# Attention values as matmul weights on two column halves, probabilities transposed through a scaled diagonal

## What was changed

Values become the weights (64 columns) and the transposed probabilities the moving operand (128 columns); heads 2p and 2p+1 write the two halves of 64 partitions of one PSUM area, so the result comes out transposed already. The two transposes of `y` columns 0 to 255 and VectorE's division go away. Instead VectorE makes, for each head, a diagonal of one over the row sums (`over_sum`), and the transpose of the probabilities becomes a plain matmul with that diagonal as the moving operand. Heads of a pair are turned one after the other before their values are multiplied, and the logits of head 2 move from slot 3 to slot 4. For the sample tile the transposed result is copied to `yaS`.

```diff
@@ -198,17 +198,20 @@
 
 def logit_slot(t):
 
-    return [0, 1, 3, 5] if t < NPT else [0, 0, 2, 2]
+    return [0, 1, 4, 5] if t < NPT else [0, 0, 2, 2]
 
 
 def prob_slot(t, h, v):
 
-    return 2 * h + 1 + v if t < NPT else h + 1
-
-
-def ya_slot(t):
-
-    return 9 if t < NPT else 6
+    return ([1, 3, 6, 7] if v == 0 else [4, 5, 8, 9])[h] if t < NPT else h + 1
+
+
+def group_at(t, h, v):
+
+    return groups_before(t) + 2 * (len(block_groups(t)) * (h // 2) + v) + h % 2
+
+
+YA_SLOT = 6
 
 
 def bank_uses(t):
@@ -300,6 +303,8 @@
         y = sb("y", [128, D])
         yT = sb("yT", [128, KD, 128])
         whole, split = [lm[:], yT.rearrange("p k n -> p (k n)")], [rel[:, 0, :], rel[:, 1, :]]
+        over_sum = lambda n, h: y[0:n, 128 * (h % 2):128 * (h % 2) + n]
+        yaS = y[:, SMP:SMP + 2 * SMP].rearrange("p (k n) -> p k n", k=2)
         probs = lambda t, h: (whole if t < NPT else split)[h % 2]
         idx8 = sb("idx8", [128, 8], U32)
         slots_i = sb("slots_i", [128, NT, 2], I32)
@@ -836,10 +841,10 @@
                 def spread(h, v):
 
                     b0, nb = groups[v]
-                    g = gb + len(groups) * h + v
+                    g = group_at(t, h, v)
                     act.wait_ge(S("pT_ps"), g + 1)
                     if g >= 2:
-                        act.wait_ge(S("pv_done"), g - 1)
+                        act.wait_ge(S("pv_done"), g // 2)
                     full = [b for b in range(b0, b0 + nb) if K - 128 * b >= 128]
                     if full:
                         last = copy(pT[:, g % 2, 0:len(full), 0:n], h4(TA, 128, n)[:, 0:len(full)])
@@ -856,11 +861,15 @@
                     if s < 10:
                         for h, v in [(h, v) for h in range(H) for v in range(len(groups)) if prob_slot(t, h, v) == s]:
                             spread(h, v)
+                    if t == NPT and s == YA_SLOT:
+                        act.wait_ge(S("pv_done"), groups_before(t + 1) // 2)
+                        copy(yaS[:], h4(MA, 128, n)[:, 0:2]).then_inc(S("ya_saved"), 1)
                     for g in (0, 1) if s == 10 else ():
                         act.wait_ge(S("yT_ps"), 2 * t + g + 1)
                         if t:
                             act.wait_ge(S("parts_ps"), 4 * t)
-                        copy(yT[:, 4 * g:4 * g + 4, 0:n], h4((TA, MA)[g], 128, n)).then_inc(S("yT_ready"), 1)
+                        k0 = 2 if g == 0 and t == NPT else 0
+                        copy(yT[:, 4 * g + k0:4 * g + 4, 0:n], h4((MA, TA)[g], 128, n)[:, k0:4]).then_inc(S("yT_ready"), 1)
                     if s == 13:
                         act.wait_ge(S("ln1_scale"), t + 1)
                         A.activation(x1[0:n], x1[0:n], ACT.Identity, bias=sm(n, NB1), scale=sm(n, RSTD1)).then_inc(S("x1_normed"), 1)
@@ -1073,6 +1082,11 @@
                 n, K = tokens(t), keys(t)
                 ng = len(block_groups(t))
                 for s in attend_slots(t):
+                    for h in [h for h in range(H) if logit_slot(t)[h] == s - 1]:
+
+                        dve.wait_ge(S("probs_ready"), H * t + h + 1)
+                        step(V.reciprocal(sm(n, AINV + h), sm(n, ASUM + h)))
+                        TS(over_sum(n, h), ident[0:n, 0:n], sm(n, AINV + h), None, ALU.mult).then_inc(S("over_ready"), 1)
                     for h in [h for h in range(H) if logit_slot(t)[h] == s]:
                         dve.wait_ge(S("logits_ps"), H * t + h + 1)
                         if 0 < t < NPT and h == 0:
@@ -1084,20 +1098,12 @@
                             dve.wait_ge(S("route_ps"), t)
                         if h >= 2:
 
-                            dve.wait_ge(S("pT_ps"), groups_before(t) + ng * (h - 1))
+                            dve.wait_ge(S("pT_ps"), group_at(t, h - 2, ng - 1) + 1)
                         if t == 0 and h == 0:
                             dve.wait_ge(S("p_ps"), 2)
                         step(V.tensor_tensor_reduce(probs(t, h)[0:n, 0:K], logit_bank(t, h)[0:n, 0:K], score[0:n, t % 2, 0:K], 1.0, -3.0e38,
                                                     ALU.add, ALU.max, sm(n, AMAX + h)))
                         TS(sm(n, ANEG + h), sm(n, AMAX + h), -HA ** -0.5, None, ALU.mult).then_inc(S("lm_ready"), 1)
-                    if s == ya_slot(t):
-                        if t == NPT:
-                            dve.wait_ge(S("yT_ps"), 2 * t)
-                        dve.wait_ge(S("probs_ready"), H * (t + 1))
-                        step(V.reciprocal(sm(n, AINV, H), sm(n, ASUM, H)))
-                        dve.wait_ge(S("pv_done"), groups_before(t + 1))
-                        TT(y[0:n, 0:WA].rearrange("p (h d) -> p h d", h=H), MA[0:n, 0:WA].rearrange("p (h d) -> p h d", h=H),
-                           sm(n, AINV, H).unsqueeze(2).to_broadcast([n, H, HA]), ALU.mult).then_inc(S("ya_ready"), 1)
                     if s == 13:
                         dve.wait_ge(S("x0_back"), 16 * (t + 1))
                         for q in range(QS) if t == NPT else ():
@@ -1431,22 +1437,23 @@
 
                 def turn(h, v):
                     b0, nb = groups[v]
-                    g = gb + len(groups) * h + v
+                    g = group_at(t, h, v)
                     if v == 0:
-                        pe.wait_ge(S("probs_ready"), H * t + h + 1)
+                        pe.wait_ge(S("over_ready"), H * t + h + 1)
                     if g:
                         pe.wait_ge(S("pT_ready"), g)
                     if g == gb and t:
                         pe.wait_ge(S("x1T_ready" if t < NPT else "yT_ready"), 2 * t)
                     for b in range(b0, b0 + nb):
                         kb = min(128, K - 128 * b)
-                        last = tr(TA[0:kb, 128 * (b - b0):128 * (b - b0) + n], probs(t, h)[0:n, 128 * b:128 * b + kb])
+                        last = mmul(TA[0:kb, 128 * (b - b0):128 * (b - b0) + n], probs(t, h)[0:n, 128 * b:128 * b + kb], over_sum(n, h),
+                                    start=True, stop=True)
                     last.then_inc(S("pT_ps"), 1)
 
-                def values(h, v):
+                def values(p, v):
                     b0, nb = groups[v]
-                    g = gb + len(groups) * h + v
-                    pe.wait_ge(S("pT_ready"), g + 1)
+                    g = group_at(t, 2 * p, v)
+                    pe.wait_ge(S("pT_ready"), g + 2)
                     if g == gb and t == NPT:
                         pe.wait_ge(S("yT_ready"), 2 * t)
                     elif g == gb and t:
@@ -1454,8 +1461,10 @@
                     for b in range(b0, b0 + nb):
                         kb = min(128, K - 128 * b)
                         vv = va[0:kb, b, :] if t < NPT else (vc[0:kb, b, :] if b < 2 else va[0:kb, t, :])
-                        last = mmul(MA[0:n, HA * h:HA * h + HA], pT[0:kb, g % 2, b - b0, 0:n], vv[:, HA * h:HA * h + HA],
-                                    start=(b == 0), stop=(128 * b + kb == K))
+                        for h in (2 * p, 2 * p + 1):
+                            r = HA * (h % 2)
+                            last = mmul(MA[r:r + HA, 128 * p:128 * p + n], vv[:, HA * h:HA * h + HA], pT[0:kb, h % 2, b - b0, 0:n],
+                                        start=(b == 0), stop=(128 * b + kb == K))
                     last.then_inc(S("pv_done"), 1)
 
                 for s in attend_slots(t):
@@ -1463,10 +1472,10 @@
                         if s and logit_slot(t)[h] == s:
                             logits(h)
                     if s < 11:
-                        for h in range(H):
+                        for p in range(2):
                             for v in range(len(groups)):
-                                if prob_slot(t, h, v) + 1 == s:
-                                    values(h, v)
+                                if prob_slot(t, 2 * p + 1, v) + 1 == s:
+                                    values(p, v)
                         for h in range(H):
                             for v in range(len(groups)):
                                 if prob_slot(t, h, v) == s:
@@ -1475,16 +1484,18 @@
                         if s == 0 and logit_slot(t)[h] == 0:
                             logits(h)
                     if s == 10:
-                        pe.wait_ge(S("ya_ready"), t + 1)
                         pe.wait_ge(S("yb_ready"), t + 1)
                         pe.wait_ge(S("yc_ready"), t + 1)
                         pe.wait_ge(S("pT_ready"), groups_before(t + 1))
                         if t == NPT:
                             pe.wait_ge(S("x1T_ready"), 2 * t)
-                        four(y[0:n], n, 0).then_inc(S("yT_ps"), 1)
-                        four(y[0:n], n, 1).then_inc(S("yT_ps"), 1)
+                        for k in range(2, KD):
+                            last = tr((MA, TA)[k // 4][:, 128 * (k % 4):128 * (k % 4) + n], y[0:n, 128 * k:128 * k + 128])
+                            if k % 4 == 3:
+                                last.then_inc(S("yT_ps"), 1)
```

(7 more changed lines are left out.)

## The computation

```python
def _dsa_attend(q, qi, wi, qpos, k, v, ki, topk):
    ...
    logits = jnp.einsum('bthd,btjhd->bthj', q.astype(F32), kg) * HD_A ** -0.5
    logits = jnp.where(valid[:, :, None, :], logits, -jnp.inf)
    p = jax.nn.softmax(logits, axis=-1)
    return jnp.einsum('bthj,btjhd->bthd', p, vg)
...
    y = jnp.concatenate([ya.reshape(B, T, W_A), yb, yc], axis=-1) @ w_out.astype(F32)
```

## Baseline

| | before |
|---|---|
| median time | 1314.08 us |
| profiled execution: its time, its span | 1311.34 us, 1309.6 us |
| busy TensorE matmul (PE), weight load (PEld) | 1122.2 us (86%), 744.3 us (57%) |
| busy VectorE (DVE), ScalarE (ACT) | 663.3 us (51%), 404.7 us (31%) |
| mean granted clock of TensorE | 0.893 |
| L1429, logits: PE busy, and idle just before it, ended by DVE L1092 | 51.0 us, 36.6 us |
| L1457, values: PE busy, and idle just before it | 48.1 us, 10.2 us |

### Its profile

How to read it: one execution, slowest core, us unless ns; L and a number is a source line. 1 busy time by engine, 2 the same in 40 slices (tenths; PEclk the granted TensorE clock), 3 DMA queues, 4 the chain that set the end, 5 groups by cost and what they waited for, 6 DMA issues and landing times. The chain is left out here.

```text
span 1309.6 us, 16607 instructions
## 1 busy us (share of the span) xinstructions
PE 1122.2 (86%) x6003; PEld 744.3 (57%) x6003; DVE 663.3 (51%) x1922; ACT 404.7 (31%) x867; POOL 413.3 (32%) x444
## 2 busy tenths in 40 slices
PE   5799799999999999899799968949960899999950
PEld 2466465565575565475466547526530777788730
DVE  1013322776776877877888888885343000000006
ACT  1143342431531532442253244124210222212216
POOL 7112204405315406405511640221033233333216
PEclk9899899999999899899889978855765899999985
DMA  9986863762763553463436425340010999999845
GB/s 277 300 274 182 299 221 97 238 193 85 237 195 112 188 176 98 164 178 116 147 117 194 133 95 166 97 137 17 17 51 11 268 324 324 316 310 310 228 96 210
DMA packets 151653, 235.62 MB, mean 180 GB/s; under 512 B 22731, under 2 KB 125042, under 8 KB 151442
## 3 DMA queue, kind: packets, MB, share of 16 engines
q1 hardware_dynamic: 139266, 203.08, 48.8%
q0 software_dynamic: 10544, 31.06, 9.5%
q10 hardware_dynamic: 1760, 0.40, 0.1%
HBM read 206.97 MB, written 31.74 MB: 182 GB/s over the span
## 5 line engine op out<-in xcount | busy, mean ns | idle before, releaser
L1364 PE MATMUL bank_pair<-win,xT 128*128 128x384 f32 (+3 forms) x1024 | 390.1, 531 | 14.5 <-DMA win<-in_w_in 13.3
L1364 PEld LDWEIGHTS bank_pair<-win,xT 128*128 128x128 f32 x1024 | 195.6, 198 | 158.0 <-issue 70.5
L1019 DVE TENSOR_SCALAR_CACHE_REDUCE mark<-score,found 128x512 uint16<-128x512 f32 (+4 forms) x155 | 156.3, 1008 | 3.2
L1497 PE MATMUL bank_pair<-w_out,yT 128*128 128x512 f32 x256 | 115.2, 603 | 0.0
L658 POOL TENSOR_TENSOR small<-small,pexp 128x4 f32<-128x4 f32 (+1 forms) x9 | 9.4, 1045 | 289.7 <-DVE small L1259 289.7
L1497 PEld LDWEIGHTS bank_pair<-w_out,yT 128*128 128x128 f32 x256 | 48.5, 193 | 61.8 <-issue 60.4
L1429 PE MATMUL bank_pair<-kT,qT 64*128 64x512 f32 (+3 forms) x96 | 51.0, 648 | 36.6 <-DVE small L1092 36.6
L1870 DVE TENSOR_TENSOR hT<-gate,bank_pair 128x160 f32<-128x160 f32 x32 | 10.3, 321 | 128.3 <-ACT gate L1828 128.3
L689 POOL TENSOR_SCALAR rel<-rel,zw 128x512 f32<-128x512 f32 (+4 forms) x33 | 48.1, 1458 | 41.6 <-ACT rel L812 39.5
L1771 POOL DMA_INDIRECT xg<-x_rows,id_h x32 | 29.3, 915 | 100.5 <-PE bank_pair L1890 93.7
L1457 PEld LDWEIGHTS bank_pair<-va,pT 128*128 128x128 f32 (+1 forms) x296 | 45.0, 219 | 26.6 <-ACT pT L715 14.3
(11 more groups left out here) (393 smaller groups left out, 2086.7 us busy)
## 6 DMA issues: line engine op xcount, KB each, us to landing
win<-in_w_in SPq DMA_DIRECT2D x90, 768.0 KB, 4.5
win<-in_w_in SPq DMA_DIRECT2D x18, 1024.0 KB, 6.0
win<-in_w_in SPq DMA_DIRECT2D x18, 840.0 KB, 5.1
win<-in_w_in SPq DMA_DIRECT2D x18, 800.0 KB, 4.4
wg<-in_w_exp_gate SPq DMA_DIRECT2D x12, 1024.0 KB, 17.2
wu<-in_w_exp_up SPq DMA_DIRECT2D x12, 1024.0 KB, 20.3
wd<-in_w_exp_down SPq DMA_DIRECT2D x12, 1024.0 KB, 19.3
x<-in_x_prompt SPq DMA_DIRECT2D x8, 512.0 KB, 6.9
```

What stands on the lines that cost most here:

```text
L1019: step(TS(mark[0:n, 0:K], sc, least[0:n], None, ALU.is_ge, ALU.add, accum_out=count))
L1364: last = mmul(zb[0:n, 0:w], xT[:, kk, 0:n], win[:, i % NWIN, k, 0:w], start=(kk == 0), stop=(kk == KD - 1))
L1497: last = mmul(SC[0:n, 512 * c:512 * c + 512], yT[:, k, 0:n], w_out[:, k, 512 * c:512 * c + 512], start=(k == 0), stop=(k == KD - 1))
```

## Expected

TensorE and VectorE hold each other in turn, with TensorE's slots 1 to 13 on the path. Some 17 us added, less 10 to 13 and 2, leaves 2 to 5 us, nearly cancelled by less idle and no division: 1314 us, range 1303 to 1326.

## Measured

The kernel now needs 0.64% more time.

| | before | after |
|---|---|---|
| median time, runs side by side | 1310.84 us | 1318.76 us |
| ratio after to before, 95% interval | | 1.0064 [1.0041, 1.0086] |
| profiled execution, its span | 1309.6 us | 1317.2 us |

The account below looks back on a forecast made before the run.

Parts of the forecast that it names:

- the price of the instructions: On TensorE: each block and head turned costs 0.11 to 0.12 us more; a values record falls from 0.10 to 0.06-0.07 us.
- the added records: Turning probabilities on TensorE: a scaled transpose needs two matmul records, 144 times about 0.11 to 0.12 us, some 17 us.
- These nearly cancel: TensorE's extra 2 to 5 us stands against reduced idle ahead of the values and the division that goes: no change, 1314 us.
- the gain: Attention on TensorE: 288 values records give back 10 to 13 us, two transposes fewer per prompt tile 2 us, plus some idle.
- the two transposes of `y` that go: In each prompt tile TensorE does two transposes fewer, saving 2 us.
- the 10.2 us of idle ahead of the values: TensorE's idle before the values products: wider spacing of turn and values should take away some of the 10.2 us.
- The sum: TensorE's added and saved record times, by distances between starts: 2 to 5 us more, set against idle and the division.
- the warning: Head 2's moved logits and turns waiting for VectorE couple the engines more tightly; slower, about 1345 us.
- the small scalings: On VectorE: eight small scalings and reciprocals per tile fit into its waits for TensorE.
- The strongest way to a slower kernel: Tighter coupling costs each of four tiles with two key groups some 8 us, about 1345 us; slower by over 2%: 0.05.
- no change: Whole kernel: 1314 us, range 1303 to 1326 us; chance of staying within 2% 0.92.

## Looking back

### Why the prediction was right and wrong

The main cause of the 8 us: turning the probabilities by a scaled diagonal makes every transpose a float32 matmul, two records in place of one, and about three quarters of TensorE's extra time for it arrives in the kernel's time, while more than half of what the other half of the change saves on TensorE is spent waiting. With plain transposes put back in the changed kernel, and the wait for the diagonal kept (the division replaced by a constant in the exponent), it took 1307.02 us in place of 1318.76 us: by the ratios to the kernel before, 0.9968 and 1.0064, the extra records cost 12.6 us (about 4 us either way). In the kernel before, with the transposes alone turned into matmuls against the identity, the time rose to 1331.76 us, ratio 1.0162 [1.0107, 1.0217]; TensorE was busy 28.3 us more there, and the stretch from the first `w_out` product to the end of the routing became 20.6 us longer.

**Right: the price of the instructions.** The prediction took 0.11 to 0.12 us for each added record and 0.06 to 0.07 us for a record of the values on two halves; the trace after shows 0.12 and 0.064 us. It put the added records at some 17 us; they cost 12.6 us in the changed program and about 21 us in the old one. Busy time rose by 20.8 us for the turns and fell by 22.1 us for the values, more than these prices make, since part of the attention runs at a lower clock: in the 108 us before tile 7's `w_out` product the granted clock was 0.62 in the kernel before, and 64 records of the values were busy for 15.7 us, against 6.4 us for 48 records before tile 5's (granted clock 0.94).

The Trainium skill, page "TensorEngine Tiling (Array Packing)", section "Performance Considerations", recommends for a moving operand of 64 columns to swap the operands and use two column tiles. The trace agrees as far as the instruction goes, 0.10 to 0.064 us a record, and weight loads of 157 in place of 222 ns.

**Wrong: "These nearly cancel".** The step that failed is the gain. The prediction counted 10 to 13 us given back by the values, 2 us by the two transposes of `y` that go, and part of the 10.2 us of idle ahead of the values, all at par with the added TensorE time. What they gave back was about 6 us (3.5 to 9.3 us by the interval): with transposes put back, the division replaced by a constant and no wait for the diagonal, so that the values on halves, the new order and VectorE's new operations are what is left of the change, the kernel took 1304.92 us, ratio 0.9951 [0.9929, 0.9973]. In the same stretch TensorE was busy 18.5 us less there than before and idle 10.6 us more; the stretch as a whole became 7.9 us shorter.

The sum put the new order at nothing; it stood only in the warning that the moved logits couple the engines. The idle ahead of the values did shrink, from 10.2 to 1.3 us in the changed kernel, and the wait for the division went. But another wait grew, ahead of the routing's small matmul in slot 3, which needs VectorE's choice of experts: 10.4 us before, 17.0 us in the changed kernel, 25.7 us in the one with transposes and no wait for the diagonal. Before the change head 0's values and the logits of head 2 ran ahead of that wait; the new order puts both into slot 4, behind it. In the attention of tiles 6 and 7, which holds 3.8 and 5.8 us of the 25.7 us, VectorE's choice comes as long after its first row maximum as it did before (15.1 us, and 15.4 against 15.5 us), so VectorE's new operations didn't open these two; with tiles 2 and 3 it comes 1.7 and 1.1 us later, a part of waits of 3.0 and 1.4 us. How many microseconds of the lost gain are due to the order is open: no run took the order by itself.

**Half right: the small scalings "fit into VectorE's waits".** For VectorE that is what the traces show: 14.4 us of new diagonals and reciprocals, and TensorE's waits for the row maximum are 36.1 us in place of 36.6 us. But TensorE's wait for the result had no term in the sum and stood only in the warning. It takes 12.6 us of the trace and stands in 9 places. Its price in time is small: with transposes in place of the matmuls and a constant in place of the division, the kernel took 1307.02 us with the wait and 1304.92 us without it, about 2 us, not clear of zero. In the trace the waits that went (some 13 us, for ScalarE's copies and for the division) and the one that came nearly balance.

**The sum.** 12.6 us for the records and 2.2 us for the wait, less 6.4 us given back, make the 8.4 us measured (0.64% of 1310.84 us). They must, since each is the difference of two neighbours in one row of kernels: this splits the loss and is no check of it. The strongest way to a slower kernel that the prediction named, a loss of 8 us in each of four tiles by tighter coupling, did not come: from the first `w_out` product to the end of the routing the changed kernel is 9.7 us longer in all. The measured time was in the range, but "no change" was not the outcome. The records came out some 4 us cheaper than counted, by the middle of their interval; that the miss stayed at 8 us is in part this luck.

### What to carry to other kernels

Scaling through the diagonal of a transpose is not free for float32: in this kernel it doubles the records of every block, and it makes TensorE wait for the sums before the first block can be turned. Saved and added time on one engine need not weigh the same. Here 28.3 us of added TensorE work made the trunk (the woven stretch with attention and routing) 20.6 us longer, in the old order, and 18.5 us of saved work made it 7.9 us shorter, in the new one. So before two such terms are set against each other, look for the next wait of that engine behind the saving; and when an operation is moved to a later slot, look which wait it used to fill.

### What the runs showed of the hardware

The granted clock fell in one place after two waits that follow closely on each other. In the iteration that ends with tile 2's `w_out` product the changed kernel shows two stretches at a lower clock (windows view: us, then busy us and records of PE, PEld, DVE, ACT, POOL, then granted clock, DMA share, GB/s):

```profile
298.28:338.00 39.72, 36.87 (x150) 20.64 (x148) 23.87 (x65) 8.57 (x17) 18.00 (x16) 1.00 0.48 161
338.00:346.00 8.00, 7.74 (x20) 4.83 (x21) 5.78 (x22) 5.49 (x11) 3.16 (x7) 0.57 0.00 1
...
392.00:397.10 5.10, 5.10 (x16) 3.05 (x15) 4.86 (x12) 0.42 (x3) 4.75 (x5) 0.67 0.31 114
```

Before the first drop, to mostly the lower of the two levels (1.2 GHz), TensorE had been idle for 1.75 us, for the row maximum, and 1.37 us, for the diagonal. In the kernel before, with one such wait of 1.83 us, this whole iteration ran at 1.00. The iteration is 5.1 us longer in the changed kernel, the most of any iteration in these two profiles.

The same 8 us, from 2 us after the start of the logits that end the first wait, can be read in the other kernels. The rows are, in this order: the changed kernel with transposes and a constant in place of the division, TensorE still waiting for the diagonal; the same without that wait; and the kernel before with its transposes turned into matmuls against the identity, where there is no such wait either.

```profile
335.20:343.20 8.00, 7.72 (x18) 4.53 (x19) 6.24 (x24) 6.01 (x12) 3.25 (x8) 0.57 0.00 1
334.30:342.30 8.00, 7.99 (x24) 3.78 (x23) 7.62 (x27) 7.44 (x13) 4.78 (x9) 1.00 0.34 103
337.30:345.30 8.00, 8.00 (x24) 4.38 (x25) 7.51 (x26) 7.48 (x13) 4.76 (x9) 0.79 0.10 16
```

Three more kernels, without division and constant, agree: 0.59 with transposes and the wait, 1.00 with transposes and no wait, 0.79 with matmuls against the identity and no wait. So all three kernels with the second wait show 0.57 to 0.59 here, and the five without it 0.79 or 1.00. What the drop costs is open: the two kernels with transposes and the constant took 95.7 us for this iteration with the wait and 96.1 us without it, against 93.7 us before; the one without it waits 2.98 us for the routing instead. Over the whole run the mean granted clock is 0.893 before and after the change.
